# Peer value product of a two-layer decoder trunk: seven block products for eight in one expert pair of each body

### Which function is being tuned?

```python
for l in range(2):                                   # x: (1, 256, 1024) float32
    x = x + concat[Retention(z), RWKV7(z), GLA(z)] @ w_out[l]     # z = rms_norm(x) @ w_in[l]
    h = rms_norm(x)
    # peer_ffn: 8 heads of product-key retrieval, 16 experts each, of 16384 experts
    act = gelu(einsum('td,ted->te', h, u[eidx])) * gate
    x = x + einsum('te,ted->td', act, v[eidx])       # u, v: (16384, 1024) for each layer
y = rms_norm(x)
```

### What does the change do?

In bodies 1 to 30 of each layer the first pair of expert groups is computed with seven block products (p1 to p7, of a 2 x 2 by 2 x 2 block product with sums of blocks on both sides) where eight stood. The blocks are two token blocks x two expert groups, and two expert groups x two column halves. The second pair (c0 to c3) stays as it was. The ring of value splits has six slots now. VectorE makes the four sums of value blocks (T1 to T4), the lows of the seven products' value operands and the lows of activations; GpSimd makes four sums of activation blocks, their low, and the lows of c0 to c3. Products p1, p5, p6 and p7 gather in PSUM banks of their own (4 to 7), and `fold` adds the sums of these banks to x after the last body. The raw values are loaded in halves of 512 KB.

```diff
--- before.py
+++ after.py
@@ -64,6 +64,11 @@
 LATE = 4 * QB
 SCRATCH = 75
 GATE_SCALE = 2.0 ** 15
+V_ORDER = ("p1", "p2", "p3", "c0", "p7", "p6", "p5", "c1", "p4", "c2", "c3")
+V_LEN, V_SLOTS = len(V_ORDER), 6
+V_ALL = 8 + V_LEN * (N_BODY - 2) + 8
+V_POOL, V_DVE = ("c0", "c1", "c2", "c3"), ("p1", "p2", "p3", "p7", "p6", "p5", "p4")
+V_DVE_ALL = 8 + len(V_DVE) * (N_BODY - 2) + 8
 D_FEW, P_MANY = (2, 6), (0, 1, 3, 4, 5, 7)
 D_MANY, P_FEW = (0, 1, 2, 4, 5, 6), (3, 7)
 
@@ -221,6 +226,13 @@
         HOT = [v.bitcast(F16).rearrange("p (m n) -> p m n", m=16) for v in (ht_flat[:, 0:1024], ht_flat[:, 1024:2048], HOTX[:, :])]
         GATEH = HOTX[:, 0:128].bitcast(F16)
         DECODE = PS[:, 0:4, :].rearrange("p b n -> p (b n)").rearrange("p (m u n) -> p m u n", m=8, u=16)
+        hth_flat, htl_flat = (v[:, :, :].rearrange("p c n -> p (c n)") for v in (HTH, HTL))
+        VH, VL = ([*(e[:, s, :] for s in range(4)), h[:, 1024:1536], h[:, 1536:2048]] for e, h in ((EH, hth_flat), (EL, htl_flat)))
+        A11H, A2H, ASH = hth_flat[:, 0:128], hth_flat[:, 128:384], hth_flat[:, 512:1024]
+        A11L, A2L, ASL = htl_flat[:, 0:128], htl_flat[:, 128:384], htl_flat[:, 512:1024]
+        T1, T2, T3, T4 = (ht_flat[:, 512 * i:512 * (i + 1)] for i in range(4))
+        ASUM, ATOP = HOTX[:, 0:512], HOTX[:, 512:768].rearrange("p (e n) -> p e n", e=2)
+        B11, B12, B21, B22 = (RING[:, 0, 512 * i:512 * (i + 1)] for i in range(4))
         FROW = BIG[:, 0:D]
         YOUT = BIG[:, D:D + NT * D].rearrange("p (t d) -> p t d", t=NT)
 
@@ -276,7 +288,8 @@
         u_hi, u_lo, u_done, u_act = sem("u_hi"), sem("u_lo"), sem("u_done"), sem("u_act")
         stage1_done, ones_ready, u_mul = sem("stage1_done"), sem("ones_ready"), sem("u_mul")
         hot_eq, hot_gate, quad_done, quad_out = (sem(n) for n in ("hot_eq", "hot_gate", "quad_done", "quad_out"))
-        vring = [sem("v0_landed"), sem("v1_landed")]
+        v_landed = [sem("v0_landed"), sem("v1_landed"), sem("v2_landed"), sem("v3_landed")]
+        s_made, s_hi, s_lo, c_lo, t_made, folded = (sem(n) for n in ("s_made", "s_hi", "s_lo", "c_lo", "t_made", "folded"))
         v_hi, v_lo, a_hi, a_lo, v_done = sem("v_hi"), sem("v_lo"), sem("a_hi"), sem("a_lo"), sem("v_done")
         peer_out = sem("peer_out")
         final_row, y_ready, stored = sem("final_row", False), sem("y_ready", False), sem("stored", False)
@@ -309,6 +322,32 @@
                 return u_lo, 2 * (FREE - 1) + 6 * (j - FREE) + D_MANY.index(m) + 1
             return u_lo_pool, 8 + 6 * (FREE - 1) + 2 * (j - FREE) + P_FEW.index(m) + 1
 
+        def v_upto(j):
+            return V_LEN * j - 3
+        def v_at(name, j):
+            return V_LEN * j - 2 + V_ORDER.index(name)
+        def v_slot(name):
+            return V_ORDER.index(name) % V_SLOTS
+        def lo_at(name, j):
+            if name in V_POOL:
+                return c_lo, 4 * j - 3 + V_POOL.index(name)
+            return v_lo, 7 * j + 2 + V_DVE.index(name)
+        def slot_left(name, j, first):
+            o = V_ORDER.index(name)
+            if o >= V_SLOTS:
+                return v_upto(j) + o - V_SLOTS + 1
+            if first:
+                return 5 + o if o < 4 else 1
+            return v_upto(j) - V_LEN + 1 + (o + V_SLOTS if o + V_SLOTS < V_LEN else o)
 
         block = ctx.enter_context(nc.Block())
 
@@ -347,6 +386,11 @@
                         sp.wait_ge(*u_lows_made(4 * i + 3, j - 1, few))
                         sp.dma_start(RING[:, i, :], u_t[l, 2 * j + i]).then_inc(uring[i], 16)
 
+                def load_v(c, j):
+                    half = slice(c % 2 * D, (c % 2 + 1) * D)
+                    sp.dma_start(RING[:, c // 2, half], v_t[l, 2 * j + c // 2, :, half]).then_inc(v_landed[c], 16)
                 for i in range(2):
                     sp.wait_ge(u_lo_pool, 4 * i + 4)
                     sp.dma_start(RING[:, i, :], u_t[l, 2 + i]).then_inc(uring[i], 16)
@@ -361,13 +405,22 @@
                 for i in range(2):
                     sp.wait_ge(*u_lows_made(4 * i + 2, N_BODY - 1, False))
                     sp.wait_ge(*u_lows_made(4 * i + 3, N_BODY - 1, False))
-                    sp.dma_start(RING[:, i, :], v_t[l, i]).then_inc(vring[i], 16)
-                with sp.Fori(1, 32) as j:
-                    for i in range(2):
-                        sp.wait_ge(v_lo, 8 * j + 4 * i - 4)
-                        sp.dma_start(RING[:, i, :], v_t[l, 2 * j + i]).then_inc(vring[i], 16)
+                    for c in range(2):
+                        load_v(2 * i + c, 0)
+                for c in range(4):
+                    sp.wait_ge(v_lo, 2 * c + 2)
+                    load_v(c, 1)
+                with sp.Fori(2, N_BODY) as j:
+                    sp.wait_ge(t_made, 4 * j - 5)
+                    load_v(0, j)
+                    sp.wait_ge(t_made, 4 * j - 4)
+                    load_v(1, j)
+                    sp.wait_ge(*lo_at("c1", j - 1))
+                    load_v(2, j)
+                    sp.wait_ge(*lo_at("c3", j - 1))
+                    load_v(3, j)
                 for i in range(2):
-                    sp.wait_ge(v_lo, 252 + 4 * i)
+                    sp.wait_ge(v_lo, V_DVE_ALL - 4 + 4 * i)
                 first_loads(L - 1)
 
                 sp.wait_ge(arrived, 4)
@@ -803,9 +856,9 @@
                         i = after.index(m)
                         quad(i, 3 * (j - QB) + i)
 
-            def v_half(m, j, first):
+            def v_half(m, j, first, lows):
                 e, f = m // 2, m % 2
-                pe.wait_ge(v_lo, 8 * j + m + 1)
+                pe.wait_ge(v_lo, lows + m + 1)
                 pe.wait_ge(a_lo, 4 * j + e + 1)
                 for t in range(NT):
                     o = PS[:, 2 * t + f, :]
@@ -815,6 +868,46 @@
                     pe.matmul(o, a_hi_t, EL[:, m % 4, :], start=False, stop=False, skip_group_check=True)
                     mm = pe.matmul(o, a_lo_t, EH[:, m % 4, :], start=False, stop=True, skip_group_check=True)
                 mm.then_inc(v_done, 1)
+            def v_product(name, j, bank, a_hi_t, a_lo_t, start):
+                pe.wait_ge(*lo_at(name, j))
+                o, s = PS[:, bank, :], v_slot(name)
+                pe.matmul(o, a_hi_t, VH[s], start=start, stop=False, skip_group_check=True)
+                pe.matmul(o, a_hi_t, VL[s], start=False, stop=False, skip_group_check=True)
+                pe.matmul(o, a_lo_t, VH[s], start=False, stop=True, skip_group_check=True).then_inc(v_done, 1)
+            def v_classic(name, j, e, f):
+                pe.wait_ge(*lo_at(name, j))
+                s = v_slot(name)
+                for t in range(NT):
+                    o = PS[:, 2 * t + f, :]
+                    a_hi_t, a_lo_t = AH[:, e, t * P:(t + 1) * P], AL[:, e, t * P:(t + 1) * P]
+                    pe.matmul(o, a_hi_t, VH[s], start=False, stop=False, skip_group_check=True)
+                    pe.matmul(o, a_hi_t, VL[s], start=False, stop=False, skip_group_check=True)
+                    mm = pe.matmul(o, a_lo_t, VH[s], start=False, stop=True, skip_group_check=True)
+                mm.then_inc(v_done, 1)
+            def v_body(j, first):
+                a12, a22 = slice(0, P), slice(P, S)
+                s1, s3, s2, s4 = (slice(i * P, (i + 1) * P) for i in range(4))
+                pe.wait_ge(a_lo, 4 * j + 1)
+                v_product("p1", j, 4, A11H, A11L, first)
+                pe.wait_ge(a_lo, 4 * j + 3)
+                v_product("p2", j, 0, A2H[:, a12], A2L[:, a12], False)
+                pe.wait_ge(s_lo, j)
+                v_product("p3", j, 1, ASH[:, s4], ASL[:, s4], False)
+                v_classic("c0", j, 0, 0)
+                v_product("p7", j, 7, ASH[:, s3], ASL[:, s3], first)
+                v_product("p6", j, 6, ASH[:, s2], ASL[:, s2], first)
+                v_product("p5", j, 5, ASH[:, s1], ASL[:, s1], first)
+                v_classic("c1", j, 0, 1)
+                v_product("p4", j, 2, A2H[:, a22], A2L[:, a22], False)
+                pe.wait_ge(a_lo, 4 * j + 4)
+                v_classic("c2", j, 1, 0)
+                v_classic("c3", j, 1, 1)
 
             with pe.Fori(0, L) as l:
                 turn_h(HN, 0)
@@ -889,11 +982,13 @@
                     u_and_quads(j, (1, 4, 6))
                 u_and_quads(N_BODY - 1, (1,))
                 for m in range(8):
-                    v_half(m, 0, True)
-                with pe.Fori(1, 32) as j:
-                    for m in range(8):
-                        v_half(m, j, False)
-                pe.wait_ge(v_done, 256)
+                    v_half(m, 0, True, 0)
+                v_body(1, True)
+                with pe.Fori(2, N_BODY - 1) as j:
+                    v_body(j, False)
+                for m in range(8):
+                    v_half(m, N_BODY - 1, False, V_DVE_ALL - 8)
+                pe.wait_ge(v_done, V_ALL)
                 pe.sem_inc(arrived, 1)
                 pe.wait_ge(go, l + 1)
 
@@ -1046,23 +1141,71 @@
```

(165 more changed lines are left out.)

### What did one profiled run look like?

The page is one execution under the profiler, slowest core; times in us unless marked ns, Lnnn a source line. Parts: engine busy times, 40 slices in busy tenths (PEclk is TensorE's granted clock), DMA queues, the critical chain, the costliest instruction groups (busy, mean ns, idle before and its releaser), DMA issues.

```text
span 2179.1 us, 45295 instructions
## 1 busy us (share of the span) xinstructions
PE 2089.8 (96%) x14548; PEld 1896.7 (87%) x14548; DVE 1441.2 (66%) x3050; ACT 1314.5 (60%) x3093; POOL 388.9 (18%) x342
## 2 busy tenths in 40 slices
PE   7889899999999999999998998999999999999997
PEld 7889499999999988888788895999999998888886
DVE  5764349778887666666567633496778886666665
ACT  5530145699999655555565302556999995555554
POOL 0312007632222100000003120175322220000000
PEclk9999999999999999999999998999999999999999
DMA  5320244444444555555552102444444445555554
GB/s 210 116 78 1 97 155 165 165 171 157 156 168 157 176 192 192 192 192 192 192 189 97 59 1 98 173 174 166 162 155 170 156 155 191 194 193 192 192 192 184
DMA packets 47464, 338.82 MB, mean 155 GB/s; under 512 B 5649, under 2 KB 5777, under 8 KB 6929
## 3 DMA queue, kind: packets, MB, share of 16 engines
q1 hardware_dynamic: 47376, 337.73, 43.2%
HBM read 336.66 MB, written 1.05 MB: 155 GB/s over the span
## 4 chain that ended last, share of the span: by engine, by line
PE 85%; DVE 9%; ACT 2%; DMA 2%; issue 1%; DVEq 0%; SPq 0%; ACTq 0%; PEldq 0%
PE ps L815 11%; PE ps L814 11%; PE ps L816 11%; PE ps L784 10%; PE ps L786 9%; PE ps L785 9%; PE ps L687 3%; PE ps L407 2%; PE ps L408 2%; PE ps L409 2%; PE ps L550 2%; PE ps L564 1%; PE ps L794 1%; PE ps L795 1%; PE ps L423 1%; DVE expert_lo L1320 1%
## 5 line engine op out<-in xcount | busy, mean ns | idle before, releaser
L784 PE MATMUL ps<-h_t_hi,expert_hi 128*128 128x256 f32 x2048 | 591.3, 289 | 12.3 <-DVE expert_lo L1686 8.5
L785 PE MATMUL ps<-h_t_lo,expert_hi 128*128 128x256 f32 x2048 | 578.5, 282 | 0.0
L786 PE MATMUL ps<-h_t_hi,expert_lo 128*128 128x256 f32 x2048 | 578.2, 282 | 0.0
L1869 POOL TENSOR_TENSOR expert_lo<-w_ring,expert_hi 128x512 fp32r<-128x512 f32 x204 | 289.8, 1429 | 772.1 <-ACT expert_hi L975 770.4
L784 PEld LDWEIGHTS ps<-h_t_hi,expert_hi 128*128 128x128 f32 x2048 | 391.6, 191 | 15.6 <-ACT big L980 8.2
L814 PE MATMUL ps<-expert_hi,act_hi 128*128 128x512 f32 x1024 | 398.4, 389 | 0.0
L815 PE MATMUL ps<-expert_lo,act_hi 128*128 128x512 f32 x1024 | 398.4, 389 | 0.0
L816 PE MATMUL ps<-expert_hi,act_lo 128*128 128x512 f32 x1024 | 398.3, 389 | 0.0
L785 PEld LDWEIGHTS ps<-h_t_lo,expert_hi 128*128 128x128 f32 x2048 | 392.0, 191 | 0.0
L786 PEld LDWEIGHTS ps<-h_t_hi,expert_lo 128*128 128x128 f32 x2048 | 391.6, 191 | 0.0
L975 ACT CAST expert_hi<-w_ring 128x512 fp32r<-128x512 f32 x512 | 308.0, 614 | 98.3 <-PE ps L786 83.7
(11 more groups left out here) (294 smaller groups left out, 3279.2 us busy)
## 6 DMA issues: line engine op xcount, KB each, us to landing
w_ring<-u_t SPq DMA_DIRECT2D x128, 1024.0 KB, 4.8
w_ring<-v_t SPq DMA_DIRECT2D x128, 1024.0 KB, 4.8
w_ring<-w_in SPq DMA_DIRECT2D x32, 1024.0 KB, 4.8
w_ring<-w_q SPq DMA_DIRECT2D x16, 1024.0 KB, 4.8
w_ring<-w_out SPq DMA_DIRECT2D x8, 1024.0 KB, 4.8
big<-xconst SPq DMA_DIRECT2D x2, 1666.0 KB, 9.5
w_ring<-keys SPq DMA_DIRECT2D x2, 1024.0 KB, 4.7
big<-rows SPq DMA_DIRECT2D x2, 576.0 KB, 11.2
```

The costliest lines, as they stand in the source:

```text
L784: pe.matmul(o, w_hi[:, c, :], HTH[:, d, :], start=d == 0, stop=False)
L785: pe.matmul(o, w_hi[:, c, :], HTL[:, d, :], start=False, stop=False)
L786: mm = pe.matmul(o, w_lo[:, c, :], HTH[:, d, :], start=False, stop=d == DC - 1)
L1869: pool.tensor_tensor(EL[:, m % 4, :], RING[:, m // 4, (m % 4) * 512:(m % 4 + 1) * 512], EH[:, m % 4, :].bitcast(F32), ALU.subtract).then_i ...
```

### How long did it take before?

| what | value |
| --- | --- |
| time before, median of 3 runs | 2187.45 us (2179.83 to 2189.59) |
| the profiled execution | 2180.91 us |
| its span in the trace | 2179.1 us |
| TensorE matmuls, busy | 2089.8 us, 96% of the span |
| VectorE busy | 1441.2 us, 66% |
| ScalarE busy | 1314.5 us, 60% |
| GpSimd busy | 388.9 us, 18% |
| chain that ended last, share of TensorE | 85% |
| the three lines of value matmuls (L814 to L816) in that chain | 33% |
| granted TensorE clock, mean | 0.986 |

### What was expected?

The prediction took a loop through all four engines to bound the new body at 13.9 us against 10.86: about 3.0 us x 60, 182 us, plus 8 for the fold, giving 2372 us, range 2320 to 2425.

### What happened to the run time?

Slower: a run takes 17.1% more time than it did.

| | before | after |
| --- | --- | --- |
| median | 2188.52 us (4 runs) | 2560.5 us (2556.54 to 2565.03, 4 runs) |
| ratio after to before | | 1.171 (95% interval 1.167 to 1.175) |
| span of the profiled execution | 2179.1 us | 2560.2 us |
| a body of the value stage | 10.86 us | 17.05 us (mean of 24; 16.97 to 17.22) |
| granted TensorE clock, mean | 0.986 | 0.927 |

The page of the changed kernel. The chain that ended last had 85% of TensorE before; now GpSimd has 18% of it, and another 20% is "issue", time for which the profile shows no wait; in the traced body these pieces lie between GpSimd's operations.

The account below looks back on a forecast made before the run.

Parts of the forecast that it names:

- the bound: Value stage before: TensorE's matmuls start every 0.226 us without a gap, 48 a body, 10.86 us, hiding the helpers' steps.
- the loop: New body: p7, c3's high and low, sums, their high, p2's high, VectorE's row, products close at 13.9 us against 10.86.
- the first edge: c3 takes p7's ring slot, so its high waits for p7 of the body before: 0.3, 0.57 and 0.14 us.
- the short sums: GpSimd after c3's low: a copy of 256 columns, four sums of 128 and two waits, some 2.4 us.
- the term for VectorE's row: VectorE makes in order p2's low, three sums of 0.65 us, two activation lows of 0.41 and p3's low: 4.2 us.
- the price of the matmuls: TensorE needs p3, c0 and p7 after VectorE's row: 2.7 us.
- the fold: After the last body, about eight VectorE additions of 0.65 us, of which some 4 us a layer show: 8 us.
- The other side: GpSimd's short sums and lows run ahead, the loop never closes, 10.2 us a body, about 2155 us; chance of faster 0.05.

### Why the prediction had the direction and most of the loop right and half of the size

The forecast was 2372 us with a range of 2320 to 2425; the kernel took 2560.5. It was slower, as forecast, but by 372 us and not by 184.

In what follows p1 to p7 are the seven block products and c0 to c3 the plain products; a body has them in the order p1, p2, p3, c0, p7, p6, p5, c1, p4, c2, c3; T1 is one of VectorE's sums of value blocks.

**The main cause.** A body of the value stage grew from 10.86 to 17.05 us in the mean (17.2 in the traced one), because seven products for eight took 0.68 us from TensorE, which had been the bound, and put GpSimd's and VectorE's work into a loop that takes longer than the matmuls. Two parts make it up, of about the same size. The first is the order of the work. GpSimd makes the lows of c2 and c3 and only then the next body's sums of activations, ScalarE puts p2's high behind the high of those sums, and VectorE starts seven operations after it. With GpSimd's operations replaced by ones of about the same length that hardly read SBUF, and TensorE's wait filled with extra matmuls, this order alone gave a body of 13.9 us and 2374.1 us in all, 186 us over the kernel before. The second is that VectorE and GpSimd stand still for each other, and the lower clock that follows: undoing these two, with the order kept, was worth the other 186 us of 372. With the wait for the sums moved as well and no extra matmuls, 145 us more were gone, and the kernel took 2228.9 us.

**Right: the bound, and the loop but for one edge.** The prediction said that TensorE had been the bound, that it would stop being so, and that p7, c3's high and low, the sums, their high, p2's high, VectorE's row and the products close a loop of 13.9 us. All of it is in the trace but the first edge: GpSimd's chain starts from c0, whose slot c2 takes (ScalarE waited 1.24 us for c0's last matmul), and c3's high lay ready 0.65 us before GpSimd came to it. As c0 ends a fixed 0.68 us before p7, the sum doesn't change. From p7's last start to p2's low the prediction had 6.9 us and the trace 7.05. Inside, the short sums were said to take 2.4 us and took 2.8, 0.47 of it lost by a copy of 256 columns that took 0.87 us beside VectorE's low of p1 and takes 0.40 alone. Moving the wait for the sums behind p3's high, nothing else, took 109 us off, so the order is a cause and not only a description.

That the run without mutual waiting gave 13.90 us, the predicted figure, is in part luck. Its three parts were 7.24, 3.83 and 2.83 us, where the prediction had 6.9, 4.2 and 2.7; the terms as written add up to 13.8; and the memsets in place of the copy kept the length that it has when it waits for VectorE. (Rounding apart, 2372 us is what 13.8 us a body gives, while the 182 us and 8 us of the prediction would give 2377.)

**Wrong: the term for VectorE's row.** The first step that failed said that VectorE makes p2's low, three sums, two activation lows and p3's low in 4.2 us, at the prices of a stage of before in which GpSimd does nothing. The row took 5.5 us (1041.99 to 1047.50). Each price was right for VectorE alone (0.68 us), but p2's low took 1.37 and T1 1.75 us, as GpSimd worked on the low of the sums and on c0's low at that time. The prediction named VectorE's slowing only as a width of its range. That it is a standing still, and not an even slowing, shows in the ends: each of the two ended 0.6 us after the GpSimd operation that it met. When these two GpSimd lows were shortened to 32 columns, with VectorE untouched, both VectorE operations took 0.69 us and the kernel 110 us less. It goes both ways: where VectorE had work without a gap, two GpSimd lows took 4.6 us instead of 2.6.

It is GpSimd's reading that does it, and not its being at work. With single-column memsets in its place, VectorE's p2 low took 0.69 us beside them. And in the trace of the kernel before, during one GpSimd memset of 7424 columns (6.30 us), two of VectorE's lows took 0.68 us each, while the next, beside a GpSimd low, took 1.77. The Trainium skill states this on the page "SBUF — State Buffer", in "Who interferes with whom": a VectorE instruction with two SBUF inputs contends with a GpSimd instruction that reads SBUF, and not with one that only writes it. The traces agree, with 1.77 and 0.68 us for the same instruction. So the price of a meeting could be read before the change: the trace of before has it, in a stage in which both engines make lows.

**Wrong: the price of the matmuls, as the lower clock was left out.** The second step that failed had TensorE need 2.7 us for p3, c0 and p7, at 0.226 us a matmul. In the trace 4.7 us passed from the end of p3's low (1047.50) to p7's last start (1052.16). After standing still for 4.88 us TensorE ran at a granted clock of 0.50, the level of 1.2 GHz, and nine matmuls, p2's three among them, took 4.0 us instead of 2.0. In the traced body these two terms are the whole miss: 1.3 us for the row and 2.0 us for the matmuls, of 3.3. Their shares in the time can't be read off so, though. Filling the wait with 16 matmuls made most bodies only 0.4 us shorter and the time 23 us, since the time won for TensorE pushed GpSimd's lows into VectorE's row. With the mutual waiting removed in part as well, filling gave 24 us. (The filled kernels ran once each; four runs of the changed kernel lie within 8.5 us.) How much it would give with the mutual waiting gone altogether wasn't run by itself, so the split of the 186 us between the two stays open beyond this: shortening two lows alone gave 110.

**Right: the fold is small.** The sums behind the last body were said to cost 8 us, and 6 were measured (2.8 us a layer).

**The other side.** The case in which GpSimd runs ahead and the body falls to 10.2 us didn't come about. Even with the wait for the sums moved and the mutual waiting gone a body took 11.5 us and the kernel 2228.9 us, 1.020 (1.017 to 1.023) of before. The three matmuls saved in a body of 48 aren't won in this form of the body.

### What carries over to other kernels?

Before work is moved off a saturated engine, write down the loop of slot releases and program orders through all engines: here the helper that finished the last low of a body and then made the sums that the next body's third product needs had none to spare, since the second product's high stood behind them on ScalarE. Price VectorE operations with two SBUF inputs and GpSimd operations that read SBUF as one engine wherever they can meet; here the meetings and the lower clock behind them cost as much as the loop itself. And when several waits hide each other, remove them together in one run, as the single removals (23 us for the clock, 110 us for two meetings) say little of the 186 us that all of it was worth.

### What did the runs show of the hardware?

- GpSimd and VectorE, subtractions of 512 columns of float32: alone 1.29 and 0.68 us; when they meet, VectorE up to 1.78 us and two GpSimd operations 4.59 us. A GpSimd copy of 256 columns: 0.40 us alone, 0.87 when it meets VectorE.
- GpSimd wasn't served first when it came into VectorE's row: a low begun at 1042.56 was over only at about 1045.8, while VectorE worked without a pause to 1044.68; the next one then took 1.34 us.
- One GpSimd memset of 7424 columns (6.30 us) left VectorE's lows at 0.68 us. A row of 32 memsets of one column took 1.12 us, 0.035 us each, and left them at 0.69.
- In a body with a standing still of 4.9 us TensorE ran at the lower level for 4 us afterwards. Extra matmuls of 3.8 us in the same place held the level of 2.4 GHz in some bodies and not in all (granted clock 0.97 over 800 to 1100 us, against 0.87).
